# Two chained transformer blocks with eight experts: 96 instead of 128 places per expert in the gathered rows

## The chip, the core and the metric

The kernel runs as one program on one NeuronCore of a Trainium2 chip. TensorE (PE in the profile) multiplies matrices, VectorE (DVE), ScalarE (ACT) and GpSimd (POOL) work on elements, and SyncE (SP) issues the transfers from the chip's memory. Each engine runs its own list of instructions, and they order each other with semaphores. The metric is the device time of the whole program in microseconds (us), less is better: the median of several runs. The profile is of one execution.

## What is computed

The reference takes 256 tokens of width 1024 through two blocks. The first has two layers, each with attention and a feed-forward part; layer 0's feed-forward part is dense (width 3584), layer 1's is a mixture of eight experts of which each token uses two. The second block is a diffusion-style block with two half feed-forward parts (width 2816), a long convolution and a differential attention. The part that the change touches is this:

```python
def swiglu(h, wg, wu, wd):
    return (jax.nn.silu(h @ wg) * (h @ wu)) @ wd

def moe_swiglu(h, router, wg, wu, wd):            # h: (1, 256, 1024)
    logits = (h @ router).astype(jnp.float32)     # (1, 256, 8)
    top_vals, top_idx = lax.top_k(logits, TOP_K)  # TOP_K = 2
    gates = jax.nn.softmax(top_vals, axis=-1)
    gate_e = jnp.sum(jax.nn.one_hot(top_idx, N_EXPERTS, dtype=jnp.float32) * gates[..., None], axis=-2)
    out = jnp.zeros_like(h)
    for e in range(N_EXPERTS):                    # 8 experts, wg and wu 1024 x 3584, wd 3584 x 1024
        out = out + gate_e[..., e:e + 1] * swiglu(h, wg[e], wu[e], wd[e])
    return out
```

How many tokens an expert gets is decided by the data: the 256 tokens make 512 choices, shared out over eight experts in any way. The inputs come from `setup_inputs(seed=0)`, which draws them from a seeded generator and scales some of them.

## The kernel before

All matrix data is float32. The large products are made in a form in which each operand is a rounded high part and a low part (the rest), and a product is the sum of three: high by high, high by low, low by high. ACT copies a weight block to its high part (L1149, L1190), DVE (L1472, L1505) and POOL (L1052) subtract to get the low part.

**Feed-forward stages.** One helper called `feed` (PE at L611, ACT at L1158, DVE at L1479) walks over the hidden width in blocks of 256: 14 blocks for width 3584, 11 for width 2816. `T` is the number of token tiles that it works on. A token tile is the stationary operand of a matmul, the weights are the moving one, 512 columns at a time. With T = 2 it takes all 256 tokens as two tiles of 128. For each block PE does, in this order: the gate and up product of this block in two halves of the contraction (`gu`, L630: 12 matmuls per half and tile), between the halves the transposes of the hidden rows of the block before (`turn`, L643), and after them the down product of the block before (`down`, L659: 12 matmuls per tile). ACT applies Silu (L1180) and DVE multiplies by the up part (L1501); ACT and DVE then split the transposed rows in high and low (L1167, L1487). The last block of a call has no next product to stand beside its transposes and down product. There are five such stages with T = 2 in the file that may run: the dense part (14 blocks), two with the same weights for two streams (ff0c, ff0x) and ff1 (11 blocks each), and one arm of the mixture.

**The mixture stage.** The router's logits, the two chosen experts and their gates are worked out. Then PE counts with triangular and full matrices of ones how many tokens chose each expert and which place each gets; DVE takes the largest of the eight counts (L1727) and writes it to `most`. Each of PE, ACT and DVE reads it and takes one of two arms (L860, L1302, L1733):

```python
            with pe.If(pe.value_load(most[0:1, 0:1], min_val=0, max_val=SEQ) < CAP + 1):
```

- The gathered arm, taken if no expert has over `CAP` tokens. For each expert a one-hot matrix gathers the chosen tokens' rows by matmuls into one tile (`gather`, L692), split into `xgs`; `feed` runs with T = 1 over it, 14 blocks; the result `ye` is put back and added to `x` by matmuls with the transposed, gated one-hot matrix (`scatter`, L705, and DVE's `add`, L1544). The next expert's gather stands ahead of the last block's transposes and down product.
- The general arm otherwise. `feed` runs with T = 2 on all 256 tokens for each expert (PE L868 to L871, ACT L1307 to L1311, DVE L1744 to L1757). After each expert DVE multiplies the whole result by the expert's gates and adds it to `x` (L1751).

In both arms all weights of the eight experts are loaded, by SP's one list of transfers, which does not branch.

Of the kernel before, what the change touches and what calls it, by code (L numbers as in the profile page):

```python
# [24 lines left out]
ALU = mybir.AluOpType  # L25
# [3 lines left out]
P = 128  # L29
SEQ = 256  # L30
D = 1024
KC = D // P
# [18 lines left out]
PI_IN = 3.1415925  # L51
CAP = P

# [80 lines left out]
def build(nc, t, out, AT1, N1, AT2, N2):  # L134
    ctx = ExitStack()
    with ctx:
# [432 lines left out]
        def _(pe):  # L569
# [41 lines left out]
            def feed(p, lhs, T, e=0, ready=None, xsm=None, after=None, before_last=None):  # L611


                nb = p["nb"]

                def gu(i, u, h):
                    a_ = e * (2 * nb) + i * 4 + (2 * (p["q"] + u) + h + 1)
                    for tt in range(T):
                        bank = tt if T == 2 else u
                        if h == 0:  # L620
                            v = ffn_count(p, T, e, i, u, tt, 3 - T)
                            if started(v):
                                pe.wait_ge(h_ready, v)
                        if tt == 0:
                            pe.wait_ge(A_split, a_)
                            if isinstance(i, int) and i == 0 and u == 0:
                                pe.wait_ge(xsm, ready + h)
                        for k in range(4 * h, 4 * h + 4):
                            for n, (l, r) in enumerate(((0, 0), (0, 1), (1, 0))):
                                m = mm(ps[:, bank, :], lhs(l, tt, k), As[:, h, r, k % 4, :], start=k == 0 and n == 0, stop=k == KC - 1 and n == 2)  # L630
                        if h == 1:
                            m.then_inc(tile_done, 2 // T)
                    if h == 0:
                        m.then_inc(A_lo_free, 1)

                def turn(i, u):
                    for tt in range(T):
                        pe.wait_ge(h_ready, ffn_count(p, T, e, i, u, tt))
                        v = ffn_count(p, T, e, i, u, tt, 1)
                        if started(v):  # L640
                            pe.wait_ge(hdT_ready, v)
                        for q in range(2):
                            m = tr(ps[:, 2 + tt, q * P:(q + 1) * P], hh[:, tt if T == 2 else u, q * P:(q + 1) * P], ident)  # L643
                        m.then_inc(tp_done, 2 // T)

                def down(i, u):
                    first = isinstance(i, int) and i == 0 and u == 0
                    for tt in range(T):
# [7 lines left out]
                        for q in range(2):  # L656
                            for n, (l, r) in enumerate(((0, 0), (0, 1), (1, 0))):
                                for half in range(2):
                                    m = mm(ps[:, 4 + 2 * tt + half, :], hds[:, buf, l, q, :], Bs[:, q, r, half * 512:(half + 1) * 512],  # L659
                                           start=first and q == 0 and n == 0, stop=q == 1 and n == 2, skip_group_check=True)  # L660
# [34 lines left out]
            def scatter(e, tt):  # L695
# [8 lines left out]
                for half in range(2):  # L704
                    last = mm(ps[:, 6 + half, :], selgT[:, tt, :], ye[:, half * 512:(half + 1) * 512], start=True, stop=True)  # L705
                last.then_inc(mixed_back, 1)

            def expert(e):
# [3 lines left out]
                def next_rows():  # L712
# [3 lines left out]
                    for tt in range(TILES):  # L716
                        last = tr(ps[:, 3, tt * P:(tt + 1) * P], selg[:, tt, :], ident)
                    last.then_inc(selg_tp, 1)
                feed(moe, lambda l, tt, k: xgs[:, l, k, :], 1, e, 2 * e + 1, xg_split,
                     after=None if first else lambda u: scatter(e - 1, u), before_last=next_rows)  # L720
# [372 lines left out]
        def _(act):  # L1093
# [64 lines left out]
            def feed(p, T, e=0, ahead=False, after=None):  # L1158
                nb = p["nb"]

                def hidden(i, u):
                    for tt in range(T):
                        act.wait_ge(tp_done, ffn_count(p, T, e, i, u, tt))
                        v = ffn_count(p, T, e, i, u, tt, 1)
                        if started(v):
                            act.wait_ge(down_done, v)
                        A(hds[:, tt if T == 2 else u, 0, :, :].rearrange("p a b -> p (a b)"), ps[:, 2 + tt, 0:FB], ACT.Copy).then_inc(hd_high, 2 // T)  # L1167

                def body(i, u, last):
# [5 lines left out]
                    for tt in range(T):  # L1175
                        act.wait_ge(tile_done, thru(p, T, e, i, u, tt))
                        v = ffn_count(p, T, e, i, u, tt, 3 - T)
                        if started(v):
                            act.wait_ge(h_ready, v)
                        A(sg[:, tt if T == 2 else u, :], ps[:, tt if T == 2 else u, 0:FB], ACT.Silu).then_inc(silu_done, 2 // T)  # L1180
                    if not last or ahead:
# [40 lines left out]
            def expert(e):  # L1222
# [4 lines left out]
                def after():  # L1227
# [4 lines left out]
                    act.wait_ge(down_done, e * (2 * NB1) + (p["s"] + 2 * NB1))  # L1232
                    A(ye[:, :], ps[:, 4:6, :].rearrange("p a b -> p (a b)"), ACT.Copy).then_inc(acc_free, 1)
                feed(p, 1, e, True, after)
# [165 lines left out]
        def _(dve):  # L1400
# [78 lines left out]
            def feed(p, T, e=0, ahead=False, after=None, before_last=None, at_end=None):  # L1479
                nb = p["nb"]  # L1480

                def hidden(i, u):
                    for tt in range(T):
                        buf = tt if T == 2 else u
                        dve.wait_ge(hd_high, ffn_count(p, T, e, i, u, tt))
                        flat = lambda v: v.rearrange("p a b -> p (a b)")
                        V.tensor_tensor(flat(hds[:, buf, 1, :, :]), ps[:, 2 + tt, 0:FB], f32(flat(hds[:, buf, 0, :, :])), ALU.subtract).then_inc(hdT_ready, 2 // T)  # L1487

                def body(i, u, last):
# [5 lines left out]
                    for tt in range(T):  # L1495
# [3 lines left out]
                        if started(v):  # L1499
                            dve.wait_ge(tp_done, v)  # L1500
                        V.tensor_tensor(hh[:, buf, :], sg[:, buf, :], ps[:, buf, FB:BW], ALU.mult).then_inc(h_ready, 2 // T)  # L1501
                    if not last or ahead:
# [451 lines left out]
```

## Time and profile before

| | |
|---|---|
| runs of the kernel, median (lowest to highest) | 3182.95 us (3180.29 to 3186.47), 3 runs |
| the profiled execution, first to last instruction (its span) | 3171.4 us |
| PE busy | 2831.4 us (89%) |
| DVE busy | 1780.9 us (56%) |
| ACT busy | 1310.3 us (41%) |
| mean granted PE clock | 0.937 |
| read from memory | 621.47 MB, 196 GB/s over the span |

For the profiled execution the profile gives the span and not a time of its own; the median of the runs lies 11.55 us above the span, which is what lies around the first and the last instruction.

A line of the profile that begins with an engine and a line number is a group of instructions of that kernel line. `out<-in` names the tiles, `128*128` is the stationary operand's partitions by columns, `128x512` the moving one's. A number in brackets at the end of a timeline row is how long the engine stood idle before the row, and behind it whose work ended that wait. A timeline row can merge several instructions: the second number is then from the first one's start to the last one's end.

### The profile page before, as it was taken

What the parts mean: (1) busy time and instruction counts of PE and PEld (TensorE: products, weight loads), DVE (VectorE), ACT (ScalarE), POOL (GpSimd) and SP (SyncE); (2) the same over time, 40 slices, a digit from 0 to 9 for tenths busy, and PEclk for the clock granted to TensorE, in tenths of its full rate; (3) what the DMA queues carried; (4) which work ended last, traced back from release to release, by engine and by line L of the source; (5) the groups of instructions that cost most, each with busy time, mean ns of one, the idle gap of its engine ahead of it and who ended that gap; (6) DMA issues with size and microseconds to landing.
All of it is one profiled execution on the core that took longest, in us unless ns stands there. A gap on an engine that the chain in (4) does not pass through costs nothing. (4 is left out here: it accounts for less than half of the span.)

```text
span 3171.4 us, 33403 instructions
## 1 busy us (share of the span) xinstructions
PE 2831.4 (89%) x11223; PEld 1975.5 (62%) x11223; DVE 1780.9 (56%) x1706; ACT 1310.3 (41%) x1553; POOL 474.5 (15%) x199
## 2 busy tenths in 40 slices
PE   6888998896899898989999998989957899898797
PEld 3336885433777676767777776877835644353586
DVE  1424552333889797988989895545533421253553
ACT  1223442122666676766667674444420000131443
POOL 0000110004223232322223231101100000000011
PEclk9989998897999999999999999999967999898898
DMA  4435542444799898999989895545420322123551
GB/s 170 159 133 199 185 160 92 146 160 172 262 308 335 287 352 274 337 309 315 321 296 349 290 338 188 188 135 186 145 87 28 132 83 80 53 80 106 182 188 54
DMA packets 441598, 623.51 MB, mean 197 GB/s; under 512 B 17368, under 2 KB 345592, under 8 KB 441208
## 3 DMA queue, kind: packets, MB, share of 16 engines
q1 hardware_dynamic: 440664, 619.43, 58.0%
q0 software_dynamic: 864, 3.15, 0.3%
q8 instruction: 44, 0.72, 0.1%
q14 instruction: 26, 0.21, 0.0%
HBM read 621.47 MB, written 1.05 MB: 196 GB/s over the span
## 5 line engine op out<-in xcount | busy, mean ns | idle before, releaser
L1472 DVE TENSOR_TENSOR As<-ringA,As 128x2048 fp32r<-128x2048 f32 x318 | 729.0, 2292 | 215.2 <-ACT As L1149 205.1
L1052 POOL TENSOR_TENSOR Bs<-ringB,Bs 128x1024 fp32r<-128x1024 f32 x159 | 436.3, 2744 | 2428.5 <-ACT Bs L1190 2428.5
L659 PE MATMUL ps<-Bs,hds 128*128 128x512 f32 x2472 | 624.9, 407 | 80.0 <-DVE hds L1487 77.4
L630 PE MATMUL ps<-As,xgs 128*128 128x512 f32 x2688 | 660.5, 396 | 11.3 <-DVE As L1472 9.8
L1149 ACT ACTIVATE As<-ringA 128x2048 fp32r<-128x2048 f32 x318 | 608.0, 1912 | 76.4 <-PE ps L604 40.4
L659 PEld LDWEIGHTS ps<-Bs,hds 128*128 128x128 f32 x2472 | 474.7, 196 | 214.3 <-issue 83.1
L630 PEld LDWEIGHTS ps<-As,xgs 128*128 128x128 f32 x2688 | 496.4, 188 | 123.5 <-DVE As L1472 14.1
L1505 DVE TENSOR_TENSOR Bs<-ringB,Bs 128x1024 fp32r<-128x1024 f32 x159 | 458.4, 2883 | 185.6 <-ACT Bs L1190 185.6
L630 PE MATMUL ps<-As,xs 128*128 128x512 f32 x2256 | 544.1, 398 | 10.4 <-DVE hh L1501 5.9
L630 PEld LDWEIGHTS ps<-As,xs 128*128 128x128 f32 x2256 | 426.1, 191 | 103.5 <-DVE hh L1501 6.7
L1190 ACT ACTIVATE Bs<-ringB 128x1024 fp32r<-128x1024 f32 x318 | 319.2, 1052 | 238.4 <-PE ps L659 238.4
L604 PE MATMUL ps<-ringA,hT 128*128 128x512 f32 (+1 forms) x640 | 271.8, 586 | 4.2 <-ACT hT L1126 2.2
L604 PEld LDWEIGHTS ps<-ringA,hT 128*128 128x128 f32 x640 | 124.4, 195 | 150.7 <-issue 147.2
L1445 DVE COPY arena<-ps 128x512 f32<-128x512 f32 (+1 forms) x24 | 16.1, 670 | 302.7 <-PE ps L604 302.7
L1167 ACT ACTIVATE hds<-ps 128x256 fp32r<-128x256 f32 x206 | 73.8, 382 | 269.9 <-PE ps L643 213.6
L1180 ACT ACTIVATE sg<-ps 128x256 f32<-128x256 f32 x206 | 78.9, 384 | 196.0 <-PE ps L630 179.1
L1140 ACT ACTIVATE arena<-ps 128x512 f32<-128x512 f32 (+1 forms) x24 | 13.9, 580 | 343.0 <-PE ps L604 343.0
L749 PE MATMUL ps<-ringA,cT 128*2 128x512 f32 x288 | 137.1, 632 | 6.6 <-ACT gateG L1205 3.4
L582 PE MATMUL ps<-c,xn 128*128 128x128 f32 x176 | 45.0, 399 | 87.9 <-DVE xn L1420 76.5
L1501 DVE TENSOR_TENSOR hh<-sg,ps 128x256 f32<-128x256 f32 x206 | 85.5, 416 | 61.0 <-ACT sg L1180 61.0
L1487 DVE TENSOR_TENSOR hds<-ps,hds 128x256 fp32r<-128x256 f32 x206 | 81.6, 415 | 59.4 <-ACT hds L1167 58.8
L604 PE MATMUL ps<-ringA,hcT 128*128 128x512 f32 x256 | 113.9, 605 | 1.1 <-issue 1.1
(274 smaller groups left out, 1789.3 us busy)
## 6 DMA issues: line engine op xcount, KB each, us to landing
ringA<-in_moe_w_gate SPq DMA_DIRECT2D x224, 512.0 KB, 4.5
ringA<-in_moe_w_up SPq DMA_DIRECT2D x224, 512.0 KB, 5.5
ringB<-in_moe_w_down SPq DMA_DIRECT2D x112, 1024.0 KB, 5.2
ringA<-in_w_ff_in SPq DMA_DIRECT2D x132, 512.0 KB, 4.6
ringA<-in_w_in SPq DMA_DIRECT2D x48, 1024.0 KB, 5.4
ringA<-in_w_ada SPq DMA_DIRECT2D x36, 1024.0 KB, 4.9
ringB<-in_w_ff_out SPq DMA_DIRECT2D x33, 1024.0 KB, 4.9
ringA<-in_dense_w_gate SPq DMA_DIRECT2D x28, 512.0 KB, 3.5
```

Of the source, the lines that this page charges most:

```text
L604: m = mm(ps[:, bank(u, tt), 0:cols], lhs(tt, k), ringA[:, a0 % 2, k, 0:cols], start=k == 0, stop=k == KC - 1)
L630: m = mm(ps[:, bank, :], lhs(l, tt, k), As[:, h, r, k % 4, :], start=k == 0 and n == 0, stop=k == KC - 1 and n == 2)
L659: m = mm(ps[:, 4 + 2 * tt + half, :], hds[:, buf, l, q, :], Bs[:, q, r, half * 512:(half + 1) * 512], start=first and q == 0 and n == 0, s ...
L749: m = mm(ps[0:2, 1, :], cT[:, k, :], ringA[:, a0 % 2, k, :], start=k == 0, stop=k == KC - 1)
L1052: G.tensor_tensor(Bs[:, 0, 1, :], ringB[:, u, 0, :], f32(Bs[:, 0, 0, :]), ALU.subtract).then_inc(B_low0, 1)
L1149: A(As[:, h, 0, :, :], ringA[:, (p["a"] + u) % 2, 4 * h:4 * h + 4, :], ACT.Copy).then_inc(A_high, 1)
L1180: A(sg[:, tt if T == 2 else u, :], ps[:, tt if T == 2 else u, 0:FB], ACT.Silu).then_inc(silu_done, 2 // T)
L1190: A(Bs[:, q, 0, :], ringB[:, b0 % 2, q, :], ACT.Copy).then_inc(B_high, 1)
L1472: V.tensor_tensor(As[:, h, 1, :, :], ringA[:, (p["a"] + u) % 2, 4 * h:4 * h + 4, :], f32(As[:, h, 0, :, :]), ALU.subtract).then_inc(A_spli ...
L1487: V.tensor_tensor(flat(hds[:, buf, 1, :, :]), ps[:, 2 + tt, 0:FB], f32(flat(hds[:, buf, 0, :, :])), ALU.subtract).then_inc(hdT_ready, 2 // T)
L1501: V.tensor_tensor(hh[:, buf, :], sg[:, buf, :], ps[:, buf, FB:BW], ALU.mult).then_inc(h_ready, 2 // T)
L1505: V.tensor_tensor(Bs[:, 1, 1, :], ringB[:, (p["b"] + u) % 2, 1, :], f32(Bs[:, 1, 0, :]), ALU.subtract).then_inc(B_low1, 1)
```

## The change

`CAP` goes from 128 to 96. In the gathered arm (T = 1) a number M = CAP of rows takes the place of P = 128: the stationary operand of the gate, up and down products has 96 columns, their results fill 96 partitions, the transposes are of 96 by 128, Silu, the product with the up part and `ye` work on 96 partitions, and the split of the hidden rows is over 2 x 96 elements instead of 2 x 128. With T = 2, M stays 128. `CAP` also stands in the comparison of the three branches.

```diff
-CAP = P
+CAP = 96

             def feed(p, lhs, T, e=0, ready=None, xsm=None, after=None, before_last=None):      # PE
                 nb = p["nb"]
+                M = P if T == 2 else CAP
...
-                                m = mm(ps[:, bank, :], lhs(l, tt, k), As[:, h, r, k % 4, :], start=k == 0 and n == 0, stop=k == KC - 1 and n == 2)
+                                m = mm(ps[0:M, bank, :], lhs(l, tt, k), As[:, h, r, k % 4, :], start=k == 0 and n == 0, stop=k == KC - 1 and n == 2)
...
-                            m = tr(ps[:, 2 + tt, q * P:(q + 1) * P], hh[:, tt if T == 2 else u, q * P:(q + 1) * P], ident)
+                            m = tr(ps[:, 2 + tt, q * P:q * P + M], hh[0:M, tt if T == 2 else u, q * P:(q + 1) * P], ident[0:M, 0:M])
...
-                                    m = mm(ps[:, 4 + 2 * tt + half, :], hds[:, buf, l, q, :], Bs[:, q, r, half * 512:(half + 1) * 512],
+                                    m = mm(ps[0:M, 4 + 2 * tt + half, :], hds[:, buf, l, q, 0:M], Bs[:, q, r, half * 512:(half + 1) * 512],
...
-                    last = mm(ps[:, 6 + half, :], selgT[:, tt, :], ye[:, half * 512:(half + 1) * 512], start=True, stop=True)
+                    last = mm(ps[:, 6 + half, :], selgT[0:CAP, tt, :], ye[0:CAP, half * 512:(half + 1) * 512], start=True, stop=True)
...
-                feed(moe, lambda l, tt, k: xgs[:, l, k, :], 1, e, 2 * e + 1, xg_split,
+                feed(moe, lambda l, tt, k: xgs[:, l, k, 0:CAP], 1, e, 2 * e + 1, xg_split,
...
             def feed(p, T, e=0, ahead=False, after=None):                                      # ACT
+                M = P if T == 2 else CAP
...
-                        A(hds[:, tt if T == 2 else u, 0, :, :].rearrange("p a b -> p (a b)"), ps[:, 2 + tt, 0:FB], ACT.Copy).then_inc(hd_high, 2 // T)
+                        A(hds[:, tt if T == 2 else u, 0, :, 0:M], ps[:, 2 + tt, 0:FB].rearrange("p (a b) -> p a b", a=2)[:, :, 0:M], ACT.Copy).then_inc(hd_high, 2 // T)
...
-                        A(sg[:, tt if T == 2 else u, :], ps[:, tt if T == 2 else u, 0:FB], ACT.Silu).then_inc(silu_done, 2 // T)
+                        A(sg[0:M, tt if T == 2 else u, :], ps[0:M, tt if T == 2 else u, 0:FB], ACT.Silu).then_inc(silu_done, 2 // T)
...
-                    A(ye[:, :], ps[:, 4:6, :].rearrange("p a b -> p (a b)"), ACT.Copy).then_inc(acc_free, 1)
+                    A(ye[0:CAP, :], ps[0:CAP, 4:6, :].rearrange("p a b -> p (a b)"), ACT.Copy).then_inc(acc_free, 1)
...
             def feed(p, T, e=0, ahead=False, after=None, before_last=None, at_end=None):       # DVE
+                M = P if T == 2 else CAP
...
-                        V.tensor_tensor(flat(hds[:, buf, 1, :, :]), ps[:, 2 + tt, 0:FB], f32(flat(hds[:, buf, 0, :, :])), ALU.subtract).then_inc(hdT_ready, 2 // T)
+                        V.tensor_tensor(hds[:, buf, 1, :, 0:M], ps[:, 2 + tt, 0:FB].rearrange("p (a b) -> p a b", a=2)[:, :, 0:M], f32(hds[:, buf, 0, :, 0:M]), ALU.subtract).then_inc(hdT_ready, 2 // T)
...
-                        V.tensor_tensor(hh[:, buf, :], sg[:, buf, :], ps[:, buf, FB:BW], ALU.mult).then_inc(h_ready, 2 // T)
+                        V.tensor_tensor(hh[0:M, buf, :], sg[0:M, buf, :], ps[0:M, buf, FB:BW], ALU.mult).then_inc(h_ready, 2 // T)
```

The list of PE's instructions holds both arms, one behind the other. In the kernel before, from the branch on, it reads (`xgs` are the gathered rows, `xn` the normalised tokens):

```order
L860 COMPARE_AND_BRANCH
L692 MATMUL ps<-arena,xn 128x128 [waits sel_ready]
L692 MATMUL ps<-arena,xn 128x128 x15
L630 MATMUL ps<-As,xgs 128x512 [waits xg_split,A_split,h_ready]
L630 MATMUL ps<-As,xgs 128x512 x11
```

and in the changed kernel, where the line numbers are one higher:

```order
L861 COMPARE_AND_BRANCH
L693 MATMUL ps<-arena,xn 128x128 [waits sel_ready]
L693 MATMUL ps<-arena,xn 128x128 x15
L631 MATMUL ps<-As,xgs 96x512 [waits xg_split,A_split,h_ready]
L631 MATMUL ps<-As,xgs 96x512 x11
```

Only the partitions of the result have changed there, 96 for 128, and no instruction has moved. The general arm, to which the branch jumps otherwise, begins in the changed kernel on PE like this (`xs` is the split form of all 256 tokens):

```order
L870 UNCONDITIONAL_BRANCH
L870 ISA
L626 REGISTER_ALU [waits h_ready]
L631 MATMUL ps<-As,xs 128x512 [waits xr_split,A_split]
L631 MATMUL ps<-As,xs 128x512 x11
L624 REGISTER_ALU
L631 MATMUL ps<-As,xs 128x512 [waits h_ready]
L631 MATMUL ps<-As,xs 128x512 x11
```

It has the same instructions in both kernels: 12 matmuls for the first tile, 12 for the second. SP's list of transfers is the same in both.

## Rows read from the trace of the kernel before

**Rows 1.** Windows of the whole kernel: engine busy time (instructions), granted clock, DMA share, GB/s.

```profile
core 0: us, PE busy (x) PEld busy (x) DVE busy (x) ACT busy (x) POOL busy (x), PEclk, DMA share, GB/s
270.00:520.00 250.00, 241.28 (x1066) 197.68 (x1066) 124.00 (x102) 98.71 (x116) 34.85 (x14) 0.98 0.50 168
795.00:1923.00 1128.00, 1050.46 (x4592) 826.22 (x4592) 964.03 (x672) 753.57 (x718) 318.59 (x112) 0.97 0.92 313
```

**Rows 2.** Groups of instructions of the mixture stage, by shape: busy, mean ns | idle.

```profile
L630 PE MATMUL ps<-As,xgs 128*128 128x512 f32 x2688 | 660.5, 396 | 11.3 <-DVE As L1472 9.8 <-DVE xgs L1551 1.5
...
L630 PEld LDWEIGHTS ps<-As,xgs 128*128 128x128 f32 x2688 | 496.4, 188 | 123.5 <-DVE As L1472 14.1 <-issue 7.9
```

**Rows 3.** Timeline of PE, gathered arm: start, duration, engine, line, form, count [idle].

```profile
836.81 2.90 PE L659 MATMUL ps<-Bs,hds 128*128 128x512 f32 x12
...
923.29 3.01 PE L659 MATMUL ps<-Bs,hds 128*128 128x512 f32 x12 [0.20 <-DVE hds L1487]
926.15 3.73 PE L692 MATMUL ps<-arena,xn 128*128 128x128 f32 x32
...
1066.15 3.73 PE L692 MATMUL ps<-arena,xn 128*128 128x128 f32 x32
```

**Rows 4.** Window of ten gathered blocks, columns as in rows 1.

```profile
836.00:923.00 87.00, 86.85 (x385) 69.13 (x383) 81.91 (x52) 62.70 (x60) 28.11 (x10) 1.00 1.00 342
```

**Rows 5.** Timeline of PE in the dense stage.

```profile
270.60 18.51 PE L630 MATMUL ps<-As,xs 128*128 128x512 f32 x72
...
294.90 5.62 PE L659 MATMUL ps<-Bs,hds 128*128 128x512 f32 x24
...
497.71 5.62 PE L659 MATMUL ps<-Bs,hds 128*128 128x512 f32 x24
503.16 0.60 PE L643 MATMUL ps<-c,hh 128*128 128x128 f32 x4
508.37 7.78 PE L659 MATMUL ps<-Bs,hds 128*128 128x512 f32 x24 [4.61 <-DVE hds L1487]
```

**Rows 6.** Timelines of ACT and DVE at the end of the dense stage.

```profile
503.42 2.00 ACT L1190 ACTIVATE Bs<-ringB 128x1024 fp32r<-128x1024 f32 x2 [5.13 <-PE ps L659]
...
505.46 2.53 DVE L1505 TENSOR_TENSOR Bs<-ringB,Bs 128x1024 fp32r<-128x1024 f32 x1 [6.71 <-ACT Bs L1190]
```

**Rows 7.** Timeline of PE, last products of the other two-tile stages.

```profile
2114.04 7.11 PE L659 MATMUL ps<-Bs,hds 128*128 128x512 f32 x24 [4.61 <-DVE hds L1487]
...
2320.29 8.09 PE L659 MATMUL ps<-Bs,hds 128*128 128x512 f32 x24 [4.61 <-DVE hds L1487]
...
3149.94 7.96 PE L659 MATMUL ps<-Bs,hds 128*128 128x512 f32 x24 [4.61 <-DVE hds L1487]
```

**Rows 8.** Timelines of DVE and PE at the start of the mixture stage.

```profile
794.87 0.17 DVE L1524 COPY small<-slots 128x2 f32<-128x2 f32 x1 [1.05 <-issue]
...
802.79 5.68 PE L630 MATMUL ps<-As,xgs 128*128 128x512 f32 x24 [1.47 <-DVE xgs L1551]
```

**Rows 9.** Timelines of DVE, ACT and PE where two-tile stages end and begin.

```profile
516.19 2.35 DVE L1695 TENSOR_TENSOR x<-x,ps 128x1024 f32<-128x1024 f32 x2 [7.54 <-PE ps L659]
...
518.63 1.06 ACT L1103 ACTIVATE xn<-x 128x1024 f32<-128x1024 f32 x1 [12.67 <-DVEq L1698]
...
1923.96 2.00 ACT L1156 ACTIVATE xs<-hcT 128x1024 fp32r<-128x1024 f32 x2 [7.47 <-DVEq L1758]
...
1926.42 12.59 PE L630 MATMUL ps<-As,xs 128*128 128x512 f32 x48 [4.51 <-DVE xs L1436]
```

**Rows 10.** Timeline of PE at the start of the second expert.

```profile
951.58 3.03 PE L630 MATMUL ps<-As,xgs 128*128 128x512 f32 x12 [1.16 <-DVE As L1472]
956.87 3.00 PE L659 MATMUL ps<-Bs,hds 128*128 128x512 f32 x12 [2.27 <-DVE hds L1487]
```

**Rows 11.** Groups of PE of the whole kernel, by shape.

```profile
L604 PE MATMUL ps<-ringA,hT 128*128 128x512 f32 x576 | 258.0, 609 | 4.2 <-ACT hT L1126 2.2 <-DVE arena L1445 1.2 <-issue 0.8
...
L749 PE MATMUL ps<-ringA,cT 128*2 128x512 f32 x288 | 137.1, 632 | 6.6 <-ACT gateG L1205 3.4 <-ACT modT L1203 3.2
```

More of the change, by code:

```diff
@@ L1485, in hidden @@
                         dve.wait_ge(hd_high, ffn_count(p, T, e, i, u, tt))
-                        flat = lambda v: v.rearrange("p a b -> p (a b)")
-                        V.tensor_tensor(flat(hds[:, buf, 1, :, :]), ps[:, 2 + tt, 0:FB], f32(flat(hds[:, buf, 0, :, :])), ALU.subtract).then_inc(hdT_ready, 2 // T)
+                        V.tensor_tensor(hds[:, buf, 1, :, 0:M], ps[:, 2 + tt, 0:FB].rearrange("p (a b) -> p a b", a=2)[:, :, 0:M], f32(hds[:, buf, 0, :, 0:M]), ALU.subtract).then_inc(hdT_ready, 2 // T)
                 def body(i, u, last):
```

## Prediction

> **What bounds the kernel now.** I read the busy time by stages first, because a share over the whole span mixes stages with different limits. The mixture stage is 1128 of 3171.4 us, and three things are nearly full in it: PE busy 1050 us, DVE 964 us, the transfers 0.92 of the time; in the dense stage PE is busy 241 of 250 us and DVE only 124, with the transfers at 0.50 [rows 1]. Then the groups by shape, to see which arm of the mixture ran: 2688 matmuls with `xgs`, which is 8 experts x 14 blocks x 24, so with 128 places the gathered arm was taken [rows 2]. Then PE's timeline in it. Ten blocks take 923.29 - 836.81 = 86.48 us, 8.65 us each, and from one gather to the next, one expert, are 1066.15 - 926.15 = 140.0 us [rows 3]. In such a stretch PE is busy 86.85 of 87.00 us and DVE 81.91 [rows 4]: PE sets the pace and DVE is 0.5 us a block behind it. In PE's timeline the reader is to see above all that one gathered block is 36 matmuls on one tile of 128 rows, and a two-tile block 72.
>
> **The change, part by part.**
>
> *Which arm runs.* `CAP` is also the number against which the branch compares the fullest expert. How full it is no view of a profile shows; it follows from the reference. Worked through to its router with its own inputs (seed 0) it gives the eight experts 59, 59, 8, 109, 74, 67, 24 and 112 tokens, 512 choices together. The mean is 64, but the draw is uneven: two experts have over 96. That agrees with the trace in what the trace can say: the fullest has 112, at most 128, and the gathered arm ran [rows 2]. With 96 places 112 < 97 is false. So I expect all three engines to take the general arm, and none of the edits with 96 columns to be executed at all. Their cost and gain are nothing in this case, except in the second rival.
>
> *What goes.* The gathered arm, from DVE's first instruction behind the branch at 794.87 us [rows 8] to the point where ACT begins the next stage's split of the tokens at 1923.96 [rows 9]: 1129.1 us. With it go the gathers, the scatters and the one-hot matrices.
>
> *What comes.* Eight calls of `feed` with two tiles, 14 blocks each. The trace has one such call with the same sizes: the dense stage. I take it apart.
> - PE's first product starts at 270.60 and the last down product ends at 508.37 + 7.78 = 516.15 [rows 5]: 245.55 us.
> - From 294.90 to 497.71 are 12 blocks of 16.90 us [rows 5], 202.81 us, without an idle row between. The next block's products cover all other engines' work here (DVE 124 of 250 us [rows 1]).
> - The stage starts slow: 72 matmuls in 18.51 us [rows 5], where 24 in a running stretch take 5.62 [rows 5]. With 396 ns for one [rows 2] starts are (5.62 - 0.396)/23 = 0.227 us apart, and 72 would take 71 x 0.227 + 0.396 = 16.52. So 1.99 us are a cold start, PE below its full clock at first. (The granted clock of the stage is 0.98 [rows 1]; a loss of 2% of 250 us is about these 2.0 us and the 2.2 us of the stage's end, below.) In the general arm only the first expert has it; for the others PE's next gate product stands right behind the last down product, with nothing between to wait for: its weights are split ahead (`ahead` is true), and the accumulators are needed only at the first down product, 24.3 us after the first product [rows 5], when DVE has long added the result (2.35 us [rows 9]).
> - The end of a call is exposed: after the last transposes at 503.16 PE stands 4.61 us until DVE has split the hidden rows [rows 5]. The wait follows the last down products: ACT copies Bs from 503.42 (2.00 us), DVE's subtraction from 505.46 (2.53 us) stands ahead of the hidden rows in DVE's queue [rows 6]. All four stages with two tiles have the same 4.61 us, in front of a down product of 7.78, 7.11, 8.09 and 7.96 us instead of 5.62 [rows 5, 7]: the pause costs PE its full clock for a while, 2.1 us on the mean. One of the four, ff0c, splits the next stage's first weights in its last block, as the general arm does for the next expert, and it makes no difference to the pause; so I take it for each expert.
> - One expert, start to next start: 245.55 - 1.99 - 0.17 (the last matmul's end lies 0.396 - 0.227 behind where the next would start) = 243.4 us. Eight, with the mean tail of 7.74 for 7.78: 1946.8 us. Plus one cold start, 1.99, and the last matmul's 0.17: 1949.0 us.
>
> The transfers are the same expert weights (8 x 3 x 1024 x 3584 x 4 bytes, 352 MB). At 1949 us for them instead of 1128 their share falls from 0.92 to about 0.53, as in the dense stage (0.50 [rows 1]), so I cost them at nothing; the cover is gone only if a block took under 8 us.
>
> *The two ends.* Start: the tokens have to be split instead of gathered. The same split ahead of ff0c takes 1926.42 - 1923.96 = 2.46 us from ACT's start to PE's first product [rows 9], so PE starts at about 794.87 + 2.46 = 797.3, against 802.79 now [rows 8]. End: 516.15 to ACT's next work at 518.63 is 2.48 us for the two additions of 128x1024 [rows 9]; the general arm copies the gates first, 0.17 us [rows 8] and a wait, so 2.8 us.
>
> *The sum.* 797.3 + 1949.0 + 2.8 = 2749.1 us for the point that lies at 1923.96 now. Everything behind it is later by 825.1 us. The span becomes 3171.4 + 825.1 = 3996.5 us; the median of the runs lies 11.55 us above the span of the profiled execution, and 3182.95 + 825.1 = 4008.
>
> *Bounds of what the trace does not show.* Seven seams between experts, in a loop. From below: no loss of clock at the end of a call, 8 x 2.1 = 17 us less, 3991. Nothing can be gained under that, as a block has 72 matmuls whatever comes. From above: each expert pays a cold start too, 7 x 1.99 = 14 us, 4022; with the first rival's stalls on top, 4046. I take the four measured ends, because they are the same code.
>
> A page of the Trainium skill gives another price of a matmul. "TensorE: Matmul & The Clock Gate", section "Back-to-back issue gap", has N / 2.4 + 2.5 ns at full clock for N moving columns, that is 216 ns for 512. The arm's 8064 matmuls at 216 instead of 227 ns would be an estimate of 91 us less, about 3917. The same lines of this kernel are measured at 227 ns, and the measurement decides.
>
> **The rivals.**
>
> *First: the seams cost more.* At the start of the second expert in the gathered arm PE waits 1.16 us for the split of As and 2.27 us for the hidden rows [rows 10], as DVE has additions, one-hot matrices and splits in one queue. If each of seven seams had that, 3.43 x 7 = 24 us, the time would be 4032. Against it: with two tiles PE has 16.9 us a block for the 9 us of DVE's work (124 us over 14 blocks [rows 1]), and the dense stage shows no such wait. It decides if DVE's additions come between PE and a split; they are 2.5 us in a stretch of 24.
>
> *Second: the gathered arm stays.* This is the case that is not slower. Its place is the branch, and it decides by one number: if the inputs on the chip gave no expert over 96 tokens, the comparison holds. Before ran as gathered with any count up to 128, so the trace does not exclude it. Against it stands the count of 112, which is 16 over; a rounding of the logits does not move 16 tokens. Then the matmuls have 96 stationary columns. A matmul with two stationary columns takes 632 ns, one with 128 takes 609 at the same 512 moving columns [rows 11]; so the stationary columns do not shorten it. The load of the stationary operand, 188 ns [rows 2], hides under the 227 ns between starts. What is left is a quarter of the two hidden splits at eight ends of experts, about 0.2 us each: 3181, no change.
>
> *Third: the gathered arm stays and is faster.* If matmuls did get shorter with fewer columns, a block could fall until DVE binds, 81.91/87.00 of 8.65 is 8.14 us, so 0.5 us x 112 = 57 us, 3126. Rows 11 speak against it.
>
> The page of the skill named above counts only the moving columns in a matmul's gap, so by its rule too this third case would bring nothing, 3183.
>
> **How the numbers follow.** Forecast, general arm as in the dense stage: 0.84, 4008, own range 3991 to 4025. First rival: 0.08, 4032. Second: 0.06, 3181. Third: 0.02, 3126. The range has to hold the first two, with the bounds of the seams: 3988 to 4040. Both cases with the gathered arm, 0.08, are left out. A measurement of this kernel tells about 0.2% (6 us) from no change, so slower 0.92, same 0.06, faster 0.02.
>
> **What the new profile would show.** Right: no matmul with `xgs`, no gather and no scatter; in the stage 8 x 14 x 48 = 5376 matmuls with `xs` and 2688 of the down product, all with 128 columns; a DMA share near 0.5; a period of 16.90 us; a pause of 4.61 us at each expert's end and down products of 7 to 8 us behind it; first product near 797. The step on the arm is wrong if `xgs` groups stand there with 96 columns. The step on the seams is wrong if an expert lasts other than 243.4 us: longer with idle rows behind DVE's splits means the first rival, shorter means that the clock held. What would make the forecast wrong at all is a fullest expert of 96 tokens or fewer.

## The result

The changed kernel takes 4004.86 us (median; 4002.65 to 4006.07, 4 runs) against 3181.62 us for the kernel before in the same measurement. The ratio is 1.2585, with a 95% interval from 1.2567 to 1.2603: the change makes the kernel 26% slower. The forecast was 4008 us in a range from 3988 to 4040.

The windows of the changed kernel's mixture stage, the first for one expert and the second for all eight (columns as in rows 1), answer to the second row of [rows 1]:

```profile
core 0: us, PE busy (x) PEld busy (x) DVE busy (x) ACT busy (x) POOL busy (x), PEclk, DMA share, GB/s
802.00:1048.00 246.00, 241.20 (x1064) 197.97 (x1065) 122.94 (x99) 101.15 (x114) 34.84 (x14) 0.98 0.55 179
802.00:2753.00 1951.00, 1912.42 (x8512) 1570.49 (x8512) 996.11 (x808) 804.65 (x909) 278.75 (x112) 0.99 0.55 181
```

The stage lasts 1951 us instead of 1128. PE is still full, 1912 of 1951 us, but DVE has fallen to half (996 us), ACT from two thirds to 805 us, which is 41%, and the transfers from 0.92 to 0.55 of the time. One expert looks like the dense stage of before: every column is close to its row [rows 1]. A stage that was near three limits at once now has one.

The groups of instructions of the changed kernel, by shape (busy, mean ns | idle before, releaser), show which arm ran:

```profile
L631 PE MATMUL ps<-As,xs 128*128 128x512 f32 x7632 | 1822.7, 395 | 16.8 <-DVE xs L1438 12.2 <-DVE hh L1503 4.7
...
L660 PE MATMUL ps<-Bs,hds 128*128 128x512 f32 x3816 | 917.7, 397 | 56.6 <-DVE hds L1489 56.6
...
L1474 DVE TENSOR_TENSOR As<-ringA,As 128x2048 fp32r<-128x2048 f32 x318 | 729.4, 2294 | 435.2 <-ACT As L1150 434.7 <-DVE x L1455 0.2
```

There is no group with `xgs`. The 7632 matmuls with `xs` are the 2256 of the other two-tile stages and 8 x 14 x 48 = 5376 new ones, all with 128 stationary columns; the 2688 with `xgs` [rows 2] are gone. One matmul takes 395 ns, where those with `xgs` took 396 [rows 2]. DVE's splits of As are as many as before (318) and as long (2294 ns, 2292 before), but DVE now stands 435 us ahead of them, 215 us before, and a gathered stretch had it busy 81.91 of 87.00 us [rows 4].

PE's timeline in the changed kernel (start, duration, engine, line, form, count [idle]):

```profile
801.87 18.82 PE L631 MATMUL ps<-As,xs 128*128 128x512 f32 x72 [6.70 <-DVE xs L1438]
...
826.48 5.61 PE L660 MATMUL ps<-Bs,hds 128*128 128x512 f32 x24
...
1029.28 5.62 PE L660 MATMUL ps<-Bs,hds 128*128 128x512 f32 x24
1034.74 0.60 PE L644 MATMUL ps<-c,hh 128*128 128x128 f32 x4
1040.13 8.07 PE L660 MATMUL ps<-Bs,hds 128*128 128x512 f32 x24 [4.80 <-DVE hds L1489]
...
1284.14 7.30 PE L660 MATMUL ps<-Bs,hds 128*128 128x512 f32 x24 [4.79 <-DVE hds L1489]
...
2745.39 7.18 PE L660 MATMUL ps<-Bs,hds 128*128 128x512 f32 x24 [4.61 <-DVE hds L1489]
2758.03 13.13 PE L631 MATMUL ps<-As,xs 128*128 128x512 f32 x48 [5.46 <-DVE xs L1438]
```

The reader is to see the dense stage of [rows 5] again: 12 blocks between 826.48 and 1029.28 are 202.80 us, 16.90 each (202.81 before), then transposes, a pause, and a down product that is longer than the usual 5.6 us.

### The profile page after: what moved, and what is told of

Its sections match the earlier page's. It is cut to its first block and busy times, and to the rows that moved or that the text cites. A ratio compares the mean times of both kernels' runs of the same rounds, so it can differ in the third digit from the quotient of the medians.

```text
span 4000.9 us, 42009 instructions
## 1 busy us (share of the span) xinstructions
PE 3697.2 (92%) x15143; PEld 2722.0 (68%) x15143; DVE 1815.2 (45%) x1844; ACT 1364.4 (34%) x1747; POOL 435.5 (11%) x199
## 5 line engine op out<-in xcount | busy, mean ns | idle before, releaser
L631 PE MATMUL ps<-As,xs 128*128 128x512 f32 x7632 | 1822.7, 395 | 16.8 <-DVE xs L1438 12.2
L631 PEld LDWEIGHTS ps<-As,xs 128*128 128x128 f32 x7632 | 1430.1, 189 | 324.1 <-issue 12.6
L660 PE MATMUL ps<-Bs,hds 128*128 128x512 f32 x3816 | 917.7, 397 | 56.6 <-DVE hds L1489 56.6
L1474 DVE TENSOR_TENSOR As<-ringA,As 128x2048 fp32r<-128x2048 f32 x318 | 729.4, 2294 | 435.2 <-ACT As L1150 434.7
L660 PEld LDWEIGHTS ps<-Bs,hds 128*128 128x128 f32 x3816 | 733.0, 192 | 216.5 <-issue 35.0
L1053 POOL TENSOR_TENSOR Bs<-ringB,Bs 128x1024 fp32r<-128x1024 f32 x159 | 396.4, 2493 | 3295.6 <-ACT Bs L1192 3295.6
L1507 DVE TENSOR_TENSOR Bs<-ringB,Bs 128x1024 fp32r<-128x1024 f32 x159 | 421.0, 2648 | 453.6 <-ACT Bs L1192 453.6
L1169 ACT ACTIVATE hds<-ps 128x256 fp32r<-128x256 f32 x318 | 104.7, 381 | 519.8 <-PE ps L644 519.8
L1182 ACT ACTIVATE sg<-ps 128x256 f32<-128x256 f32 x318 | 122.0, 384 | 444.3 <-PE ps L631 444.2
L1503 DVE TENSOR_TENSOR hh<-sg,ps 128x256 f32<-128x256 f32 x318 | 132.8, 418 | 177.5 <-ACT sg L1182 177.5
L1489 DVE TENSOR_TENSOR hds<-ps,hds 128x256 fp32r<-128x256 f32 x318 | 119.8, 418 | 200.8 <-ACT hds L1169 200.8
```

The lines of the kernel that those rows point to most:

```text
L631: m = mm(ps[0:M, bank, :], lhs(l, tt, k), As[:, h, r, k % 4, :], start=k == 0 and n == 0, stop=k == KC - 1 and n == 2)
L660: m = mm(ps[0:M, 4 + 2 * tt + half, :], hds[:, buf, l, q, 0:M], Bs[:, q, r, half * 512:(half + 1) * 512], start=first and q == 0 and n == ...
L1053: G.tensor_tensor(Bs[:, 0, 1, :], ringB[:, u, 0, :], f32(Bs[:, 0, 0, :]), ALU.subtract).then_inc(B_low0, 1)
L1182: A(sg[0:M, tt if T == 2 else u, :], ps[0:M, tt if T == 2 else u, 0:FB], ACT.Silu).then_inc(silu_done, 2 // T)
L1474: V.tensor_tensor(As[:, h, 1, :, :], ringA[:, (p["a"] + u) % 2, 4 * h:4 * h + 4, :], f32(As[:, h, 0, :, :]), ALU.subtract).then_inc(A_spli ...
L1489: V.tensor_tensor(hds[:, buf, 1, :, 0:M], ps[:, 2 + tt, 0:FB].rearrange("p (a b) -> p a b", a=2)[:, :, 0:M], f32(hds[:, buf, 0, :, 0:M]), ...
```

## The experiments

The theory is that the branch alone decides: the fullest expert has 112 tokens, `CAP` = 96 sends the engines to the general arm, and the edits to 96 columns are not executed. Its rivals are that the count is another, or that the products with 96 columns have a cost or a gain of their own. The interval behind a ratio is the 95% interval; the kernel before was run beside each version on the same chip.

**Only the comparison.** The kernel before with one number changed in each of three places:

```diff
-            with pe.If(pe.value_load(most[0:1, 0:1], min_val=0, max_val=SEQ) < CAP + 1):
+            with pe.If(pe.value_load(most[0:1, 0:1], min_val=0, max_val=SEQ) < 96 + 1):
```

> The kernel before, with 96 only in the comparison of the three branches; all products keep 128 columns. Theory (the branch decides, and the 96-column edits are not executed): 4005 us as the whole change, within 0.2%, no matmul with xgs. Rival (the time comes from the 96-wide forms of products and element work): 3182 us, with the gathered arm.

Measured: 4002.04 us against 3177.14, ratio 1.2591 (1.2568 to 1.2614). The ratio of the whole change, 1.2585, lies within this interval. The groups of this kernel:

```profile
L630 PE MATMUL ps<-As,xs 128*128 128x512 f32 x7632 | 1822.8, 395 | 16.7 <-DVE xs L1436 12.1 <-DVE hh L1501 4.7
```

These are the same 7632 matmuls. The comparison alone makes the whole difference, and the rival is out.

**Only the places.** The changed kernel with the comparison kept at 128 (it leaves out the tokens of two experts beyond the 96th place):

```diff
-            with pe.If(pe.value_load(most[0:1, 0:1], min_val=0, max_val=SEQ) < CAP + 1):
+            with pe.If(pe.value_load(most[0:1, 0:1], min_val=0, max_val=SEQ) < P + 1):
```

> The changed kernel, but the comparison keeps 128, so the gathered arm runs with 96 places. It leaves out the tokens of two experts beyond the 96th place (13 and 16 by the count worked out from the reference). Theory (stationary columns are no part of a matmul's time): 3182 us, 0 to 2 us less, ten blocks in 86.5 us as before. Rival (a matmul gets shorter with fewer columns): down to 3126 us, ten blocks in 81.4 us. Rival (the three-dimensional views over 96 columns make ACT's and DVE's splits slower than the flat ones): more than 382 and 413 ns for these, and up to 3190 us.

Measured: 3174.9 us against 3177.14, ratio 0.9988 (0.9979 to 0.9998): 0 to 7 us faster. Groups of its mixture stage:

```profile
L631 PE MATMUL ps<-As,xgs 128*96 128x512 f32 x2688 | 659.1, 396 | 11.9 <-DVE As L1474 10.5 <-DVE xgs L1553 1.5
...
L631 PEld LDWEIGHTS ps<-As,xgs 128*96 128x96 f32 x2688 | 425.2, 162 | 191.3 <-DVE As L1474 14.2 <-issue 8.4
...
L1489 DVE TENSOR_TENSOR hds<-ps,hds 128x192 fp32r<-128x192 f32 x112 | 38.7, 346 | 0.6
...
L1169 ACT ACTIVATE hds<-ps 128x192 fp32r<-128x192 f32 x112 | 36.9, 330 | 113.7 <-PE ps L644 59.0 <-issue 54.6
```

Here the 96-column form does run. The matmul keeps its 396 ns; only the load of the stationary operand falls, from 188 ns [rows 2] to 162. Both are under the 227 ns between starts, where the load was hidden anyway. The splits of the hidden rows go from 383 ns on ACT and 413 on DVE in this stage to 330 and 346, so the views with a gap do not make them slower than the flat ones. What the change could give in its own arm is thus about one part in a thousand.

**32 columns.** To be sure that 96 is not just too near to 128, the same with 32 stationary columns in the gate, up and down products (the other rows of their results are left out):

```diff
-                feed(moe, lambda l, tt, k: xgs[:, l, k, 0:CAP], 1, e, 2 * e + 1, xg_split,
+                feed(moe, lambda l, tt, k: xgs[:, l, k, 0:32], 1, e, 2 * e + 1, xg_split,
```

> The gathered arm with only 32 stationary columns in the gate, up and down products (the other rows of their results are left out), comparison at 128. Theory (only the moving columns count): starts of matmuls stay 0.227 us apart, a block 8.65 us, 3182 us. Rival (time goes with the stationary columns): PE falls behind DVE's 8.14 us a block, 3126 us, with idle rows of PE waiting for DVE.

Measured: 3172.45 us against 3180.34, ratio 0.9981 (0.9970 to 0.9992). Groups:

```profile
L632 PE MATMUL ps<-As,xgs 128*32 128x512 f32 x2688 | 661.2, 397 | 12.4 <-DVE As L1475 10.9 <-DVE xgs L1554 1.5
...
L632 PEld LDWEIGHTS ps<-As,xgs 128*32 128x32 f32 x2688 | 289.1, 109 | 324.1 <-DVE As L1475 14.5 <-issue 10.4
```

With a quarter of the columns a matmul takes 397 ns. The load has gone to 109 ns and the matmul is no shorter, so the mechanism of the third rival does not exist in this kernel. The small gain of 3 to 10 us cannot be told from that with 96 places, as the two intervals overlap.

**The threshold.** Two runs on either side of the count: the changed kernel with `CAP = 112`, and the kernel before with 111 in the comparison.

```diff
-CAP = 96
+CAP = 112
```

> The changed kernel with 112 for 96 everywhere. Theory with the count of 112 for the fullest expert: 112 < 113 holds, the gathered arm runs, 3182 us as the kernel before. Rival (the count on the chip is another, above 112): general arm, 4005 us.

> The kernel before with 111 only in the comparison. Theory: 112 < 112 fails, so general arm, 4005 us; together with the run at 112 this pins the fullest expert at exactly 112 tokens. Rival (the fullest expert has between 97 and 111): gathered arm, 3182 us.

Measured: 3175.59 us with 112, ratio 0.9997 (0.9985 to 1.0009), and 4001.88 us with 111, which is a single run. The groups of the first and of the second:

```profile
L631 PE MATMUL ps<-As,xgs 128*112 128x512 f32 x2688 | 662.1, 397 | 11.6 <-DVE As L1474 10.1 <-DVE xgs L1553 1.5
```

```profile
L630 PE MATMUL ps<-As,xs 128*128 128x512 f32 x7632 | 1820.2, 395 | 19.2 <-DVE xs L1436 12.3 <-DVE hh L1501 6.9
```

One token less in the threshold is 826 us more, and the groups show the arm in each. The fullest expert has exactly 112 tokens on the chip too, so the count that the prediction took from the reference holds, and the second rival's condition was 16 tokens away.

**The start of the stage.** My sum had PE's first product 3.7 us behind DVE's write of the count (797.3 - 793.66). The kernel before, then two timelines (DVE, ACT) of the changed kernel:

```profile
793.66 0.15 DVE L1729 CAST most<-small 128x1 int32<-128x1 f32 x1
```

```profile
796.02 0.15 DVE L1731 CAST most<-small 128x1 int32<-128x1 f32 x1
800.50 2.36 DVE L1438 TENSOR_TENSOR xs<-hT,xs 128x1024 fp32r<-128x1024 f32 x2 [4.33 <-ACT xs L1157]
...
797.53 2.00 ACT L1157 ACTIVATE xs<-hT 128x1024 fp32r<-128x1024 f32 x2 [7.86 <-issue]
```

The changed kernel's first product is at 801.87, that is 5.85 us behind 796.02: 2.2 us later than forecast. PE waits there for DVE's split. ACT began at 797.53, but DVE only at 800.50, 2.97 us later, although ACT's first half was ready at about 798.5; ahead of ff0c, where no jump lies between, DVE began 1.09 us behind ACT (1925.05 after 1923.96). The branch instruction of PE's queue (durations min/median/max, first and last start), in the kernel before and in the changed one:

```profile
L860 PEldq COMPARE_BRANCH  x2: 84/1988/3891, 794.8 to 1919.9; - x2
```

```profile
L861 PEldq COMPARE_BRANCH  x1: 3421/3421/3421, 797.1 to 797.1; - x1
```

Before it has two: 84 ns where the gathered arm follows directly, 3891 ns at that arm's end, where PE jumps over the general arm. In the changed kernel the one that leads to the general arm takes 3421 ns; the same instruction of DVE's queue is recorded there with 63 ns only:

```profile
L1735 DVEq COMPARE_BRANCH  x1: 63/63/63, 797.1 to 797.1; - x1
```

So I exchanged the arms in the program, with the comparison turned round:

```diff
-            with pe.If(pe.value_load(most[0:1, 0:1], min_val=0, max_val=SEQ) < CAP + 1):
-                gather(0)
...
-            with pe.Else():
+            with pe.If(pe.value_load(most[0:1, 0:1], min_val=0, max_val=SEQ) > CAP):
                 with pe.Fori(0, NE - 1) as e:
                     feed(moe, split_stream, 2, e, 1, xr_split)
```

> The changed kernel with the two arms exchanged in the program: the general arm directly behind the comparison, the gathered arm behind the else. Theory (a jump to a far place in the instruction list costs PE and DVE some 3.4 us, and that is why the stage started 2 us later than I forecast): first product of the stage about 2 us earlier after the comparison than in the changed kernel (3.7 instead of 5.9 us behind DVE's write of the count), and the far jump now stands at the arm's end, where it costs part of 3.9 us again, so 4003 to 4007 us in all. Rival (the late start is the cold PE and DVE work, not the jump): 5.9 us as before.

> The changed kernel once more, as the measure for the run with the arms exchanged on the same chip: 4005 us. Branch instruction of PE to the general arm 3.4 us, 0.1 us if it were not taken.

Measured: 4005.68 us (ratio 1.2592, 1.2573 to 1.2611) against 4002.11 for the changed kernel once more (1.2586, 1.2567 to 1.2605), no difference that can be told. Timelines of DVE, ACT and PE with the arms exchanged, and PE's branch instruction:

```profile
798.22 0.15 DVE L1731 CAST most<-small 128x1 int32<-128x1 f32 x1
800.41 2.36 DVE L1438 TENSOR_TENSOR xs<-hT,xs 128x1024 fp32r<-128x1024 f32 x2 [2.04 <-ACT xs L1157]
...
2753.80 2.48 DVE L1742 SCALAR_TENSOR_TENSOR x<-ps,small,x 128x1024 f32<-128x1024 f32 x2
```

```profile
799.32 2.00 ACT L1157 ACTIVATE xs<-hT 128x1024 fp32r<-128x1024 f32 x2 [9.43 <-DVE most L1731]
...
2759.20 2.00 ACT L1157 ACTIVATE xs<-hcT 128x1024 fp32r<-128x1024 f32 x2 [15.40 <-DVEq L1760]
```

```profile
801.78 10.41 PE L631 MATMUL ps<-As,xs 128*128 128x512 f32 x32 [4.41 <-DVE xs L1438]
...
2746.20 7.36 PE L660 MATMUL ps<-Bs,hds 128*128 128x512 f32 x24 [4.61 <-DVE hds L1489]
2761.66 19.52 PE L631 MATMUL ps<-As,xs 128*128 128x512 f32 x72 [8.10 <-DVE xs L1438]
```

```profile
L861 PEldq COMPARE_BRANCH  x2: 81/1995/3909, 799.3 to 2748.6; - x2
```

From the write at 798.22 to the first product at 801.78 are 3.56 us, 2.3 less than in the changed kernel and about what the sum had. At the other end PE now stands 8.10 us ahead of the next stage instead of 5.46, with a jump of 3909 ns in its queue. So the jump costs 2.3 us at the one end or 2.6 at the other, and exchanging the arms only moves it.

But it is not PE's own branch that costs them. That one is over at 797.1 + 3.42 = 800.5 in the changed kernel, and the product still waits for DVE. With the arms exchanged ACT begins 1.10 us behind the write instead of 1.51, and DVE 1.09 us behind ACT instead of 2.97: these are 0.41 and 1.88 of the 2.29 us. At the other end DVE's last addition ends at 2756.28 and ACT, which waits for a signal from DVE's queue behind the jump, starts at 2759.20, 2.92 us later. In the changed kernel, without a jump there, it is 0.28 us:

```profile
2752.81 2.48 DVE L1753 SCALAR_TENSOR_TENSOR x<-ps,small,x 128x1024 f32<-128x1024 f32 x2
```

```profile
2755.57 2.00 ACT L1157 ACTIVATE xs<-hcT 128x1024 fp32r<-128x1024 f32 x2 [12.59 <-DVEq L1760]
```

The 2.64 us between the two are just what PE's pause grew by. So the path runs over DVE's jump. No duration of a branch instruction shows it, only how late DVE's queue goes on; PE's 3.4 to 3.9 us pass beside it. Why a queue goes on late behind a jump no run here shows.

**A version that beats both.** In the gathered arm PE pauses at each expert's end, behind the last row but one of [rows 3], and DVE has work in that pause that could come later. Timeline of DVE in the kernel before, and of PE:

```profile
933.40 1.27 DVE L1539 TENSOR_TENSOR arena<-ps,vcol 128x512 f32<-128x512 f32 x2
934.60 0.41 DVE L1487 TENSOR_TENSOR hds<-ps,hds 128x256 fp32r<-128x256 f32 x1
...
944.83 2.29 DVE L1472 TENSOR_TENSOR As<-ringA,As 128x2048 fp32r<-128x2048 f32 x1 [8.62 <-ACT As L1149]
```

```profile
935.06 5.03 PE L659 MATMUL ps<-Bs,hds 128*128 128x512 f32 x12 [4.75 <-DVE hds L1487]
...
968.09 2.99 PE L659 MATMUL ps<-Bs,hds 128*128 128x512 f32 x12 [0.76 <-DVE hds L1487]
```

DVE writes the next expert's gathered rows (1.27 us) ahead of the split on which PE waits 4.75 us, and has a gap of 8.62 us soon after. I exchanged the two:

```diff
                     if last:
+                        hidden(i, u)
                         if before_last:
                             before_last()
-                        hidden(i, u)
```

> The kernel before with one thing changed: at the end of an expert DVE splits the hidden rows before it writes out the next expert's gathered rows. That takes 1.27 us of DVE's work out of PE's pause of 4.75 to 5.4 us ahead of the last down product. Theory (the pause is ended by DVE's queue): pause 3.5 to 4.1 us, 7 x 1.2 us = 8 us less, 3174 us. Rival (the gathered rows, now later, become the next wait, as the next expert's first product needs them): no gain, 3182 us.

Measured: 3166.86 us against 3180.34, ratio 0.9956 (0.9943 to 0.9970), the first version here that leaves nothing out and is faster than the kernel before beyond its interval. Timelines of DVE and PE:

```profile
933.45 0.41 DVE L1487 TENSOR_TENSOR hds<-ps,hds 128x256 fp32r<-128x256 f32 x1
933.79 1.27 DVE L1539 TENSOR_TENSOR arena<-ps,vcol 128x512 f32<-128x512 f32 x2
...
933.92 5.49 PE L659 MATMUL ps<-Bs,hds 128*128 128x512 f32 x12 [3.19 <-DVE hds L1487]
```

The split starts at 933.45 and the pause is 3.19 us for 4.75. But 13 us are more than the edit's own work, 7 x 1.27 = 8.9 us, and the spans differed by only 6.3 us. So both kernels ran again:

> The kernel before once more, for a second profile of it. The run with the hidden rows first was 14 us faster by the runs, but only 6.3 us by the two spans. Theory (the profiled execution of the kernel before was one of its fastest): a second one has a span of 3172 to 3182 us, with no group of instructions changed. Rival (a fixed amount lies outside the span): span 3171 us again at a time of 3180.

> The kernel before with the hidden rows split ahead of the next expert's gathered rows, once more. 7 x 1.2 us = 8 us by its edit; 14 us were measured (ratio 0.9956, interval to 0.9970). Theory (the edit's own size, the rest is spread of the executions): 3167 to 3173 us, ratio 0.997. Rival (the shorter pause keeps PE's full clock too): ratio 0.9956 again.

Measured: the kernel before 3179.98 us, ratio to itself 1.0006 (0.9997 to 1.0016), with a span of 3179.4 us; the other 3166.02 us, ratio 0.9960 (0.9946 to 0.9973), span 3160.0. So the first profile of before was of one of its quickest executions, and the spans say little about a gain of this size. The gain came out at 0.4% both times, and the intervals begin at 0.30% and 0.27%, where the edit's own 8.9 us are 0.28%: so it can barely be told from the edit's own work. PE's waits for the hidden rows in this stage come to 53.1 and 52.9 us in the two profiles of before and to 46.6 and 43.9 in the two of the edited kernel, without the last expert's, which the edit does not touch. The difference of the means, 7.8 us, is the edit's work. From the first gather to the last, seven experts, the profiles of before have 970.3 and 974.0 us and the edited ones 964.4 and 960.2, 9.8 us less on the mean. The granted clock of the stage was 0.97 in both of before and 0.98 in both of the edited kernel. That would agree with the rival of the clock, but two executions of one kernel differ in this stretch by about 4 us, more than the 2 that are over there, and the last 4 us lie outside the stretch. So what is more than the edit's work stays open, and the second run does not decide between its theory (0.997) and its rival (0.9956).

**One step further.** At the start of an expert DVE adds the previous expert's result ahead of the split on which PE waits 2.27 us [rows 10]. In addition to the exchange, I put this addition behind the split:

```diff
                     if not (isinstance(i, int) and i == 0 and u == 0):
                         hidden(*((i, 0) if u else (i - 1, 1)))
+                    if after and isinstance(i, int) and i == 0 and u == 1:
+                        after(0)
...
-                    if after and isinstance(i, int) and i == 0:
+                    if after and isinstance(i, int) and i == 0 and u == 1:
                         after(u)
```

> In addition to the hidden rows first, the first of the two additions of the expert before comes behind the split of the first hidden rows in DVE's queue. That addition (1.21 us) lies in PE's wait of 2.27 us at the start of each of seven experts. Theory: that wait falls to 1.1 us, 7 x 1.2 = 8 us less than the run with the hidden rows first, 3159 us. Rival (the second scatter on PE, which waits for this addition, or DVE's next split of As becomes the wait): no further gain, 3167 us.

Measured: 3162.78 us against 3177.46, ratio 0.9954 (0.9941 to 0.9968): not to be told from the step before, 0.9960 (0.9946 to 0.9973). Timelines of PE and of DVE:

```profile
953.23 3.00 PE L659 MATMUL ps<-Bs,hds 128*128 128x512 f32 x12 [0.96 <-DVE hds L1487]
...
965.78 3.01 PE L659 MATMUL ps<-Bs,hds 128*128 128x512 f32 x12 [2.10 <-DVE hds L1487]
```

```profile
952.46 0.41 DVE L1487 TENSOR_TENSOR hds<-ps,hds 128x256 fp32r<-128x256 f32 x1
952.79 1.21 DVE L1546 TENSOR_TENSOR x<-x,ps 128x1024 f32<-128x1024 f32 x1
...
958.86 3.42 DVE L1507 TENSOR_TENSOR Bs<-ringB,Bs 128x1024 fp32r<-128x1024 f32 x1
962.21 1.21 DVE L1546 TENSOR_TENSOR x<-x,ps 128x1024 f32<-128x1024 f32 x1
```

The wait at which the edit aimed fell from 2.27 to 0.96 us. The one a block later rose from 0.76 (968.09, above) to 2.10. Between the two DVE's timeline has no idle time here, and 0.76 us in the kernel before: it is the bound in this stretch, and moving work within its queue moves the wait along. The rival's outcome came, no further gain, though by another wait than the two that it named: the next split of the hidden rows.

## Why the prediction was right, and where it missed

- *Which arm runs*: right, and shown with three runs (comparison alone, 112, 111). This step carried the whole forecast, and no row of the profile could have given it. The trace only bounded the count at 128; the number came from working the reference's inputs through to the router.
- *The block*: forecast 16.90 us from [rows 5], measured 16.90.
- *The expert*: forecast 243.4 us from start to next start. Measured for the first, from 801.87 to 1048.04 (1040.13 + 8.07, less 0.16), 246.2 where 245.4 were forecast with a cold start of 2 us; for the second, to 1291.28, 243.2. The seven pauses in the loop's seams are 4.79 or 4.80 us instead of 4.61, and the down products behind them 7.07 to 8.48 us, where the four rows had 7.11 to 8.09 [rows 5, 7]. From the first product to the last down product's end, 2752.57 - 801.87 = 1950.7 us, forecast 1949.0.
- *The start*: mis-sized. The term was 2.46 us from ACT's start to the first product, and measured were 4.34 (801.87 - 797.53). I had taken a stage that is entered without a jump [rows 9]; the jump was missing in my list of what is added. The run with the arms exchanged showed its 2.3 us, 1.88 of them in DVE's late start.
- *The end*: forecast 2.8 us from the last product to ACT's next work; 2755.57 - 2752.57 = 3.0.
- *The stage in all*: from DVE's write of the count to that work of ACT, 793.66 to 1923.96 before, 796.02 to 2755.57 after: 829.3 us more, forecast 825.1. 2.2 of the 4.1 missed are the start, 1.7 the experts, 0.2 the end.
- *What lies around the span*: wrong. I took the 11.55 us between span and median as time outside the first and last instruction. The changed kernel's profiled execution took 4002.65 us with a span of 4000.9: 1.75 us outside. The rest was that the profiled execution of before was a quick one, as its second profile showed (3179.4 for 3171.4). Its stage was quick too: from the write to ACT's work the second profile has 1133.8 us, the first 1130.3, so of the 829.3 us more some 3.5 are the first profile's. The medians of the runs lie 823.2 us apart. This term was 10 us too large, the stage 4 us too small, and the 3 us between forecast and median are smaller than either: the closeness is partly luck.
- *The transfers*: forecast a share of about 0.53, measured 0.55, and among the waits of the stage there is none for a transfer.
- *The price of a matmul*: the changed kernel has 395 ns for one, and 24 of them in 5.61 or 5.62 us, so 0.227 us between starts as before; the time agrees with these. The Trainium skill's page "TensorE: Matmul & The Clock Gate", section "Back-to-back issue gap", has 216 ns for 512 moving columns, and the estimate by it was 3917 us; the measurement decided, 4004.86. The page gives the 216 ns for an isolated matmul. For a stream in which each matmul has its own weight load, as here, it has about 131 ns and says that both set the spacing, so the prediction took from it only the formula, in which the moving columns alone count. The trace agrees with neither figure, and in the runs with fewer columns the shorter load made no matmul shorter.

The first rival (seams at 3.43 us more) did not come: the seams cost 0.18 us more each. The second and third were cases of the gathered arm; it did not run. Where I made it run, a matmul took as long with fewer stationary columns, as [rows 11] had said, and the whole was 2 us faster, as the second rival had it.

## What to carry to other kernels

A size that also stands in a condition is two changes. Make each alone: here the comparison was worth 825 us and the size itself about 2. Before anything is costed, find out from the data which path will be taken; a profile shows only the path that was taken.

Cutting a matmul's stationary columns brought nothing here, because their load was hidden behind the moving operand before and after. Look whether the load is exposed before you cut columns for speed. And where an engine is nearly the bound, taking work out of the pause before its consumer needs a gap behind it in which that work fits: at the expert's end there was one of 8.62 us and the pause got shorter; at its start there was none, and the wait came back one block later.

A long record of an instruction need not lie on the path. PE's branch of 3.4 us was the conspicuous one, and the product waited for DVE, whose branch is recorded with 0.06 us.

## What the runs showed of the hardware

- PE's branch instruction took 3421 ns where it jumped over the gathered arm at the start (3421, 3481 and 3761 in three more executions), 3891 and 3909 ns where it jumped over the other arm at the end, and 81 or 84 ns where it fell through. Its branches at the ends of loops took 0.2 us at the median.
- DVE's branch instruction took 43 to 63 ns either way, yet behind a jump over the gathered arm DVE's queue went on 1.9 to 2.6 us later than where it fell through. In the kernel before, where DVE jumps over the shorter general arm, ACT starts 0.72 us after DVE's last addition (1923.96 after 1923.24), 0.4 more than without a jump.
- Executions of one and the same program differ early: the first product of the dense stage came at 270.60 us in one profile of the kernel before and, in the second one's timeline, here:

```profile
275.20 18.20 PE L630 MATMUL ps<-As,xs 128*128 128x512 f32 x72
```

- With 128, 112, 96 and 32 stationary columns the load of the stationary operand took 188, 174, 162 and 109 ns, and the matmul 396, 397, 396 and 397 ns.
